# A two-layer encoder trunk: the last two weight slots by token halves, the final norm's weights multiplied in earlier, the first slot in two halves

**Profiler page.** The page is one execution under the profiler, slowest core; times in us unless marked ns, Lnnn a source line. Parts: engine busy times, 40 slices in busy tenths (PEclk is TensorE's granted clock), DMA queues, the critical chain, the costliest instruction groups (busy, mean ns, idle before and its releaser), DMA issues.

```text
span 2305.2 us, 31124 instructions
## 1 busy us (share of the span) xinstructions
PE 2265.2 (98%) x11429; PEld 1907.0 (83%) x11429; DVE 1760.0 (76%) x1882; ACT 1291.7 (56%) x1655; POOL 289.6 (13%) x409
## 2 busy tenths in 40 slices
PE   8999999999999999999999999999999999999997
PEld 6888888788788888788889999998788888888886
DVE  5777777766888888888875564657788888888885
ACT  5555545537566666566555334335665665665663
POOL 4444555510000000000000000000000000000000
PEclk9999999999999999999999999999999999999999
DMA  9555555456679678678746555556686787787754
GB/s 259 165 152 158 148 162 146 147 165 217 201 237 267 198 238 267 200 238 272 198 159 209 183 183 182 184 183 225 189 262 198 234 277 201 225 283 205 221 173 153
DMA packets 324322, 470.49 MB, mean 204 GB/s; under 512 B 13258, under 2 KB 144627, under 8 KB 318707
## 3 DMA queue, kind: packets, MB, share of 16 engines
q1 hardware_dynamic: 318114, 424.92, 56.5%
q0 software_dynamic: 6048, 44.04, 10.3%
q10 hardware_dynamic: 48, 0.02, 0.0%
HBM read 422.79 MB, written 2.10 MB: 184 GB/s over the span
## 4 chain that ended last, share of the span: by engine, by line
PE 80%; DVE 6%; POOL 6%; issue 5%; ACT 2%; SPq 1%; DMA 0%; POOLq 0%; DVEq 0%; ACTq 0%
PE pair L432 15%; PE pair L436 15%; PE pair L434 14%; PE m L1076 7%; PE m L1081 7%; PE m L1079 7%; DVE raw L1776 3%; PE pair L459 3%; PE pair L455 3%; PE pair L457 3%; DVE w_lo L523 2%; POOL raw L765 2%; PE m L459 1%; PE m L457 1%; PE m L455 1%
## 5 line engine op out<-in xcount | busy, mean ns | idle before, releaser
L519 ACT ACTIVATE w_hi<-raw 128x1024 fp32r<-128x1024 f32 x648 | 663.8, 1055 | 497.0 <-DVE raw L1776 238.5
L523 DVE TENSOR_TENSOR w_lo<-raw,w_hi 128x1024 fp32r<-128x1024 f32 x648 | 764.8, 1221 | 210.1 <-ACT w_hi L519 207.9
L411 DVE TENSOR_TENSOR w_lo<-raw,w_hi 128x1024 fp32r<-128x1024 f32 x320 | 400.2, 1267 | 284.2 <-ACT w_hi L400 283.4
L400 ACT ACTIVATE w_hi<-raw 128x1024 fp32r<-128x1024 f32 x320 | 337.1, 1059 | 458.3 <-PE pair L436 289.7
L432 PE MATMUL pair<-w_hi,yT_hi 128*128 128x512 f32 x1280 | 506.6, 396 | 1.0 <-DVE h L1539 0.9
L436 PE MATMUL pair<-w_hi,yT_lo 128*128 128x512 f32 x1280 | 499.3, 390 | 0.0
L434 PE MATMUL pair<-w_lo,yT_hi 128*128 128x512 f32 x1280 | 498.7, 390 | 0.0
L432 PEld LDWEIGHTS pair<-w_hi,yT_hi 128*128 128x128 f32 x1280 | 240.5, 188 | 53.8 <-issue 4.3
L436 PEld LDWEIGHTS pair<-w_hi,yT_lo 128*128 128x128 f32 x1280 | 240.2, 188 | 51.4
L434 PEld LDWEIGHTS pair<-w_lo,yT_hi 128*128 128x128 f32 x1280 | 240.7, 188 | 48.1
L432 PE MATMUL pair<-w_hi,xT_hi 128*128 128x512 f32 x640 | 255.0, 398 | 0.0
(11 more groups left out here) (168 smaller groups left out, 3116.5 us busy)
## 6 DMA issues: line engine op xcount, KB each, us to landing
raw<-in_mlp_w_up SPq DMA_DIRECT2D x128, 1024.0 KB, 7.0
raw<-in_mlp_w_down SPq DMA_DIRECT2D x256, 512.0 KB, 6.5
raw<-in_ab_w_in SPq DMA_DIRECT2D x256, 256.0 KB, 3.9
raw<-in_conv_w_in SPq DMA_DIRECT2D x48, 1024.0 KB, 5.2
raw<-raw POOLq DMA_DIRECT2D x42, 1024.0 KB, 8.7
raw<-in_ab_w_out SPq DMA_DIRECT2D x64, 256.0 KB, 4.3
raw<-in_conv_w_out SPq DMA_DIRECT2D x16, 1024.0 KB, 5.1
h<-in_x SPq DMA_DIRECT2D x4, 512.0 KB, 6.1
```

Of the source, the lines that this page charges most:

```text
L400: nc.scalar.activation(w_hi[:, ring], raw[:, slot, 2 * k:2 * k + 2], ACT.Copy).then_inc(hi_ready, 1)
L411: nc.vector.tensor_tensor(w_lo[:, ring], raw[:, slot, 2 * k:2 * k + 2], w_hi[:, ring].bitcast(F32), ALU.subtract).then_inc(lo_ready, 1)
L519: nc.scalar.activation(w_hi[:, entry % HALVES], src, ACT.Copy).then_inc(hi_ready, 1)
L523: nc.vector.tensor_tensor(w_lo[:, entry % HALVES], src, w_hi[:, entry % HALVES].bitcast(F32), ALU.subtract).then_inc(lo_ready, 1)
```

**Timings so far.**

| what | value |
|---|---|
| median of three executions | 2307.1 us (2304.25 to 2307.37) |
| profiled execution, its own time | 2307.18 us |
| span of the profiled execution | 2305.2 us |
| TensorE busy | 2265.2 us, 98% of the span |
| VectorE busy | 1760.0 us, 76% |
| ScalarE busy | 1291.7 us, 56% |
| GpSimd busy | 289.6 us, 13% |
| granted TensorE clock, mean | 0.995 |
| HBM read / written | 422.79 MB / 2.10 MB |
| chain that ended last, by engine | PE 80%, DVE 6%, POOL 6%, issue 5%, ACT 2% |

**Task.**

```python
def rms_norm(x, g):
    xf = x.astype(jnp.float32)
    y = xf * lax.rsqrt(jnp.mean(xf * xf, axis=-1, keepdims=True) + EPS)
    return (y * g.astype(jnp.float32)).astype(x.dtype)

def diff_hgrn_mixer(xn, w_in, w_out, lam_p, subln_g, lb_table, hgrn_g, layer):
    B, T, _ = xn.shape
    proj = xn @ w_in
    ...
    return jnp.concatenate([oa, ob], axis=-1) @ w_out

def sq_relu_mlp(xn, w_up, w_down):
    return jnp.square(jax.nn.relu(xn @ w_up)) @ w_down

def reference(x, mix_norm_g, mlp_norm_g, final_norm_g, ab_w_in, ab_w_out, diff_lambda,
              diff_subln_g, hgrn_lb, hgrn_norm_g, conv_w_in, conv_w, conv_w_out,
              mlp_w_up, mlp_w_down):
    h = x                                    # (1, 256, 2048) float32
    for l in range(DEPTH):                   # 2 layers
        j = l // 2
        hn = rms_norm(h, mix_norm_g[l])
        if l % 2 == 0:
            h = h + diff_hgrn_mixer(hn, ab_w_in[j], ab_w_out[j], diff_lambda[j],
                                    diff_subln_g[j], hgrn_lb, hgrn_norm_g[j], l)
        else:
            h = h + short_conv_mixer(hn, conv_w_in[j], conv_w[j], conv_w_out[j])
        hn = rms_norm(h, mlp_norm_g[l])
        h = h + sq_relu_mlp(hn, mlp_w_up[l], mlp_w_down[l])     # w_down: (8192, 2048)
    return rms_norm(h, final_norm_g)
```

**Patch.** The last two slots (`D6`, `D7`) are run for token tile 0 first, over all four entries, and then for tile 1 (`last_down`). The final norm's weights are fetched with a transfer ahead of the last round's remaining weight slots; VectorE multiplies each finished block of `h` by them into `hg` (`times_gain`), and after the last block each token tile has its own sum, power and scaling by `rstd`: two blocks on VectorE, two on ScalarE. Stores go out from both queues. At the start the first slot's two halves land on different semaphores, TensorE runs the first half's products ahead of the transposes of block 1, and the parameter transfers stand behind slot 3's.

```diff
--- before.py
+++ after.py
@@ -233,6 +233,9 @@
 
         part_1 = blk[:, 0]
 
+        fin_g = raw[:, 0]
+        hg = raw[:, 2:4]
+
         pair = [pb(f"pair{i}", [P, NT, 512]) for i in range(2)]
         m01 = pb("m01", [P, 2, 512])
         m23 = pb("m23", [P, 2, 512])
@@ -245,6 +248,7 @@
 
 
         landed = [sem(f"landed{i}") for i in range(RAW)]
+        first_half = sem("first_half")
         hi_ready = sem("hi_ready")
         lo_ready = sem("lo_ready")
         w_used = sem("w_used")
@@ -278,9 +282,14 @@
         u_ready = sem("u_ready")
         cv_step = sem("cv_step")
         cv_hi, cv_lo = sem("cv_hi"), sem("cv_lo")
+
+
+        fin_product = sem("fin_product")
         fin_added = sem("fin_added")
         fin_rows = sem("fin_rows")
-        fin_ready = sem("fin_ready")
+        fin_gain = sem("fin_gain")
+        fin_rstd = sem("fin_rstd")
+        fin_dve, fin_act = sem("fin_dve"), sem("fin_act")
         stored = sem("stored")
 
         mix_pe = Steps(sem("mix_pe"), ["gateT", "qkT", "hqT", "S0", "S1", "diag", "G0", "aT", "G1",
@@ -376,23 +385,31 @@
                 sp.dma_start(raw[:, slot], src).then_inc(landed[slot], 16)
                 return
             for q in range(pieces):
-                sp.dma_start(raw[:, slot, q], src(q)).then_inc(landed[slot], 16)
+                sp.dma_start(raw[:, slot, q], src(q)).then_inc(
+                    first_half if isinstance(base, int) and base == 0 and q < 2 else landed[slot], 16)
 
         def landed_at(base, step, i):
 
 
             each, before = (64, 0) if base < MLP0_AT else (16, 48 * (MLP0_AT // RAW))
             uses = ring_at(base) // RAW + 1
+            if raw_at(base) == 0:
+
+                before -= 32
             return i * (each * step // RAW) + (each * uses + before)
 
         def split_hi(eng, base, step, i, ks=(0, 1)):
             if base >= TOTAL:
                 return
             slot = raw_at(base)
-            if 0 in ks:
+            if base == 0:
+                eng.wait_ge(first_half, 32)
+            elif 0 in ks:
 
                 eng.wait_ge(landed[slot], landed_at(base, step, i))
             for k in ks:
+                if base == 0 and k == 1:
+                    eng.wait_ge(landed[0], landed_at(0, 0, 0))
                 ring = (2 * base + k) % HALVES
                 if 2 * base + k >= HALVES:
 
@@ -524,6 +541,10 @@
                                     w_hi[:, entry % HALVES].bitcast(F32), ALU.subtract
                                     ).then_inc(lo_ready, 1)
 
+        def store(eng, tt, cb):
+            eng.dma_start(out[0, tt * P:(tt + 1) * P, cb * 512:(cb + 1) * 512], hg[:, tt, cb]
+                          ).then_inc(stored, 16)
+
         block = ctx.enter_context(nc.Block())
 
 
@@ -552,7 +573,7 @@
                                  x[0].rearrange("(t p) n -> p t n", p=P)[:, :, p * 512:(p + 1) * 512]
                                  ).then_inc(x_in[p], 16)
                 load(sp, p, 0, 0, head_columns(p // 4, p % 4, 0), 4)
-                if p == 1:
+                if p == 3:
                     parameter_loads()
             with sp.Fori(0, HEADS - 1) as i:
                 for p in range(8):
@@ -626,6 +647,10 @@
                     load_block(r + 1, "B22", slot_of(at, r, "P2"))
                     load_down(r + 1, 0)
                     load_down(r + 1, 1)
+                if layer:
+                    sp.wait_ge(lo_ready, 2 * slot_of(at, ROUNDS - 1, "P2") + 4)
+                    sp.dma_start(fin_g, final_norm_g.rearrange("(a c n) -> a c n", a=1, n=512)
+                                 .broadcast_to([P, 4, 512])).then_inc(fin_rows, 16)
                 for m in range(2, 8):
                     load_down(ROUNDS, m)
 
@@ -658,15 +683,10 @@
             mlp(MLP1_AT, 1)
 
 
-            sp.wait_ge(lo_ready, 2 * (TOTAL - 4) + 2)
-            sp.dma_start(raw[:, 0], final_norm_g.rearrange("(a c n) -> a c n", a=1, n=512)
-                         .broadcast_to([P, 4, 512])).then_inc(fin_rows, 16)
-            for cb in range(CB):
-                for tt in range(NT):
-
-                    sp.wait_ge(fin_ready, cb * NT + tt + 1)
-                    sp.dma_start(out[0, tt * P:(tt + 1) * P, cb * 512:(cb + 1) * 512],
-                                 h[:, tt, cb * 512:(cb + 1) * 512]).then_inc(stored, 16)
+            for tt in range(NT):
+                for half in range(2):
+                    sp.wait_ge(fin_dve, 2 * tt + half + 1)
+                    store(sp, tt, half)
             sp.wait_ge(stored, 16 * CB * NT)
 
 
@@ -843,7 +863,14 @@
                                         ALU.mult).then_inc(u_ready, 1)
             rstd_of(3)
             mlp(MLP1_AT, 1)
-            rstd_of(4)
+            for tt in range(NT):
+                mean = meansq[:, tt:tt + 1]
+                pool.wait_ge(fin_rstd, 3 * tt + 1)
+                nc.gpsimd.tensor_scalar(mean, mean, 1.0 / D, EPS, ALU.mult, ALU.add
+                                        ).then_inc(fin_rstd, 1)
+                pool.wait_ge(fin_rstd, 3 * tt + 2)
+                nc.gpsimd.tensor_tensor(rstd[:, 4, tt:tt + 1], mean, minus_half[:, 0:1], ALU.pow
+                                        ).then_inc(fin_rstd, 1)
 
 
         def gain_transpose_pe(n, cb):
@@ -869,7 +896,6 @@
 
             if n == 0 and j == 0:
                 gain_transpose_pe(0, 0)
-                gain_transpose_pe(0, 1)
             if j:
 
                 if j < 3:
@@ -1011,6 +1037,11 @@
                         before_slot(0, j)
                     if (c, j) == (0, 3):
                         transpose_parameters()
+                    if (c, j) == (0, 0):
+                        head_product(c, j, 0, 0, 0, 0, (0,))
+                        gain_transpose_pe(0, 1)
+                        head_product(c, j, 0, 0, 0, 0, (1,))
+                        continue
                     head_product(c, j, 4 * c + j, 0, 0, 0)
 
             pe.wait_ge(par_act, 2)
@@ -1095,6 +1126,32 @@
                         pe.wait_ge(c_lo, made(layer, r - 1, last[half]))
                     multiply(pe, slot_of(at, r, f"D{m}"), 0, 0, y_at, yT_hi, yT_lo,
                              8 * ((r - 1) % 2) + 4 * half, pair[cb % 2], m % 2 == 0, m % 2 == 1)
+
+                def last_down():
+
+                    cb = CB - 1
+                    pe.wait_ge(pair_read[cb % 2], before + 2 * (ROUNDS - 1) + cb // 2)
+                    for tt in range(NT):
+                        for n in range(4):
+                            m, k = 6 + n // 2, n % 2
+                            entry = 2 * slot_of(at, ROUNDS, f"D{m}") + k
+                            if tt == 0:
+                                pe.wait_ge(lo_ready, entry + 1)
+                            for q in range(2):
+                                kt = 8 * ((ROUNDS - 1) % 2) + 4 * half_of(ROUNDS, m) + 2 * k + q
+                                end = n == 3 and q == 1
+                                nc.tensor.matmul(pair[cb % 2][:, tt], y_at(yT_hi, kt, tt),
+                                                 w_hi[:, entry % HALVES, q],
+                                                 start=n == 0 and q == 0, stop=False)
+                                nc.tensor.matmul(pair[cb % 2][:, tt], y_at(yT_hi, kt, tt),
+                                                 w_lo[:, entry % HALVES, q], start=False, stop=False)
+                                mm = nc.tensor.matmul(pair[cb % 2][:, tt], y_at(yT_lo, kt, tt),
+                                                      w_hi[:, entry % HALVES, q],
+                                                      start=False, stop=end)
+                            if tt == 0 and n == 3:
+                                mm.then_inc(fin_product, 1)
+                            if tt == 1:
+                                mm.then_inc(w_used, 1)
 
                 def turn(r, c):
 
@@ -1134,6 +1191,10 @@
                 for m in range(8):
                     if layer == 0 and m >= 4 and m % 2 == 0:
                         gain_transpose_pe(2, m // 2 - 2)
+                    if layer == 1 and m >= 6:
+                        if m == 6:
+                            last_down()
+                        continue
                     down(ROUNDS, m)
 
             mlp(MLP0_AT, 0, 1)
@@ -1495,7 +1556,18 @@
 
                 eng.wait_ge(pair_read[cb % 2], PAIR_MLP1 - 1 + cb // 2)
                 squares(4, (cb,))
-            squares(4, (CB - 1,), fin_added)
+            for tt in range(NT):
+                eng.wait_ge(sq_done, (4 * CB + CB - 1) * NT + tt)
+                eng.wait_ge(fin_added, tt + 1)
+                nc.scalar.activation(junk, h[:, tt, (CB - 1) * 512:], ACT.Square,
+                                     accum_out=sumsq[:, tt, CB - 1:CB]).then_inc(sq_done, 1)
+                eng.wait_ge(fin_rstd, 3 * tt + 3)
+                for half in range(2):
+                    nc.scalar.activation(hg[:, tt, 2 + half], hg[:, tt, 2 + half], ACT.Copy,
```

(49 more changed lines are left out.)

**Estimate beforehand.** TensorE, busy 98% of the span with unchanged matmuls, was taken as the bound, so only start and end could move: -4.9 us at the end + 0.2 at the start = -4.7, giving 2302.4 us, range 2299.8 to 2304.8.

**After the run.** The kernel needs nearly the same time, 0.25% less.

The kernel takes 2300.95 us (median of 15; 2299.2 to 2303.62) beside 2307.01 us of the kernel before on the same chips: ratio 0.9975, 95% interval [0.9968, 0.9982], by that ratio 5.8 us less (4.2 to 7.4). The profiled execution took 2302.0 us, its span 2300.3 us. TensorE is busy for 2265.2 us as before.

What follows compares the result with a forecast made beforehand.

Steps and rivals of the forecast that it cites:

- the stores were near their limit: End: 2.10 MB flowed at 330 to 390 GB/s; only 1.05 MB is left behind the last product, about 2.9 us.
- The sum of the end: Stretch from the last product to the span's end: 4.9 us less, the end at 2300.3 us.
- rstd near 2295.1 us: Behind tile 1's last product: one add, one square, the sum, one power of 0.71; rstd 1.4 us sooner than 2296.55.
- the scaling 1.3 us: End, after rstd: four blocks scaled on two engines in about 1.3 us instead of 5.39 for eight.
- first data at 2296.5 and last at 2299.4: Tile 1's stores: first data about 0.7 us after the first scaled block, 1.05 MB in about 2.9 us.
- end 2300.3: End of the span: the same 1.0 us after the last store data at 2299.4 us.
- a few tenths back: Start: the earlier transfer of block 2 of x and slot 2 wins back a few tenths of a us.
- the sum of the start: Start: nothing won by TensorE beginning near 10.8 instead of 10.47 us; in all 0 to +0.4 us.
- The early multiplications: Gain multiplies of the first three blocks fall where VectorE has idle time; nothing expected from them.
- extra 1 MB: Transfer of the norm's weights, counted as an extra 1 MB; nothing expected from it.

**Why the prediction was right on the end and wrong on the start.**

**The main cause.** The kernel became faster because the stretch from the last product to the end of the span went from 12.93 to 8.03 us, 4.90 us. With this part of the change alone, that stretch was 8.02 us and the kernel 4.8 us (2.8 to 6.9) faster; with the new start alone it was 12.96 us and the ratio 1.0001 [0.9992, 1.0010].

**What in it counts.** The prediction said that the stores were near their limit, and that what counts is half the bytes behind the last product. That is shown. With all else of the new end kept, but the last two slots run for both token tiles together, the stretch was 12.14 us: the scaling ended 2.8 us sooner than before, and the end came only 0.8 us sooner, because 2.10 MB still had to flow at about 370 GB/s. So 4.1 of the 4.9 us hang on the order by token tiles. The larger part of them is the halved bytes: data flowed for 3.0 us instead of 5.7. The rest is mostly the shorter chain of one tile: `rstd` was ready 2.68 us behind the last product instead of 3.76, and the first data went out 4.0 us behind it instead of 5.2. Early multiplication with the scaling on two engines is worth 0.6 us on top of that order: with the weights multiplied in late, on VectorE alone, the stretch was 8.62 us.

**The sum of the end.** It was forecast as 4.9 us and measured as 4.9. Term by term: rstd near 2295.1 us, measured 2294.95 (2294.39 + 0.56, since the power for one tile takes 0.56 us and not the 0.71 that was put in); the scaling 1.3 us, measured 1.33 on ScalarE beside 0.88 on VectorE; first data at 2296.5 and last at 2299.4, measured 2296.3 and 2299.3; end 2300.3, measured 2300.3. That the absolute times agree so well is luck in one respect: the last product came at 2292.27 us in both traces, and in the four other traces it lay 0.7 to 2.7 us earlier. What the forecast can claim is the 4.9 us behind it. Its rate of 330 to 390 GB/s was read a little too even (the slices before ran from 266 to 405), which cost nothing. The two blocks on VectorE cost 0.44 us each. The Trainium skill, "VectorE: DVE Perf Modes", section "Mode 2×_2P — use both read ports for one tensor", says that a float32 operation with one tensor can run at twice the rate of one with two; this trace agrees in direction, with 0.44 us for a block times a scalar beside 0.69 for a block times the weights, a ratio of 1.6. What this brought alone no run separates; it is a part of the 0.6 us above.

**The store rate.** The 1.05 MB of tile 1 took about 3.0 us, some 350 GB/s, single slices up to 417. The Trainium skill, "DMA: Bandwidth & Descriptors", section "Where 436 GB/s comes from", gives about 358 GB/s as the HBM side's limit for one core and says that this side binds a transfer between HBM and SBUF. By that figure 1.05 MB would take an estimated 2.9 us; the mean rate agrees. With this one core at work it was no ceiling, though: single slices lie above it, and so does the mean of about 370 GB/s with all 2.10 MB behind the last product.

**The start: a step that failed.** The prediction gave it a loss of 0 to 0.4 us, since TensorE would begin with a product at 10.8 us instead of with transposes at 10.47. It did, at 10.71. Up to slot 1 it comes out about as forecast, 0.44 us behind: slot 1's first product starts at 19.92 us instead of 19.48. The step that failed is the next one, that the earlier transfers give "a few tenths back". In this trace 1.1 us came back: slot 2's first product starts at 26.24 instead of 26.60, and slot 3's at 32.17 instead of 32.86. The prediction priced TensorE's first instructions, and not what held the next slots. In the kernel before ScalarE waited 5.27 us for slot 2, whose transfer stood behind the parameters, and then had its conversions, transposed copies and squares to do one after the other. These are its conversions of slots 2 and 3 before:

```profile
21.11 2.01 ACT L400 ACTIVATE w_hi<-raw 128x1024 fp32r<-128x1024 f32 x2 [5.27 <-DMA raw<-in_ab_w_in]
...
27.35 1.99 ACT L400 ACTIVATE w_hi<-raw 128x1024 fp32r<-128x1024 f32 x2
```

and after, where slots 1 and 2 are converted in one go:

```profile
17.43 3.92 ACT L417 ACTIVATE w_hi<-raw 128x1024 fp32r<-128x1024 f32 x4
...
25.59 2.00 ACT L417 ACTIVATE w_hi<-raw 128x1024 fp32r<-128x1024 f32 x2
```

ScalarE is 1.8 us ahead by slot 3. The wait of 0.28 us before slot 2's products, for VectorE's low part of `xT` that hangs on ScalarE's high part, is gone from TensorE. Counted up to the copy of head 0's second projection group (192 matrix products in), the four traces with the new start were 0.0 to 1.1 us ahead of the 61.4 us of both traces with the old one, the kernel after 0.7 us. So in this stretch the sum of the start had the wrong sign. Which of the three parts of the new start brings it (the split first slot, the later transposes, the later parameters) was not run apart; that it is the transfer of slot 2 rests on ScalarE's wait alone.

**What stays open.** How much of the start's lead reaches the end. The lead is almost whole at 461 us (0.58 of 0.69 us in the kernel after): from the copy to the end of TensorE's long wait there, all six traces took 399.9 to 400.1 us. What follows hides it. Behind that wait and two later ones the granted clock fell to 0.50 for a few microseconds in some executions and not in others, at 1.3 to 1.8 us each time; the kernels before and after both had it three times in their traces, where it happened to cost the kernel after 0.6 us more, and so both ended their last product at 2292.27 us. Of the 15 executions of the kernel after, seven took 2299.2 to 2299.6 us with a mean granted clock of 0.998, the others 2300.95 to 2303.6 with 0.996 or 0.997. The median fell by 5.8 us (4.2 to 7.4), 0.9 more than the 4.9 of the end. The start can account for that, but so can this scatter: the kernel before, 2307.01 us in the median of 15 executions here, had 2306.12 in 33 later ones. The new start's own timed run (0.1 us more, interval about 2 us either way) doesn't show a gain.

**The early multiplications.** That they and the fetch of the norm's weights cost nothing, as forecast, is seen in TensorE's stream: from 2200 to 2292 us it is busy for 92.00 of the 92 us in both kernels. The fetch is no extra 1 MB, as the prediction had it, but the old one moved forward: both kernels read 422.79 MB.

**On the size.** A gain just at 0.2% was forecast, with nearly equal chances for more and for less; 0.25% was measured, inside the range of 2299.8 to 2304.8 us. The prediction left open on which side of 0.2% it would fall, and the measured interval of 0.18 to 0.32% still reaches just across it.

**What to carry to other kernels.**

When the output is stored at the end and the transfers already run at full rate, cheaper arithmetic behind the last product buys little: count the bytes that can't leave before it, and reorder the last products so that a part of the output is complete early. Here half the output went out under the other half's products, at no cost in matmuls. At the start, look for the slot whose transfer holds the converting engine, not only for the first instruction of the busiest one. And before two single traces are compared by a microsecond or two, compare their granted clock stretch by stretch: here it alone changed the long middle by up to 3.4 us.

**What was not expected of the hardware.**

At the start matmuls followed one another by 0.43 us and then by 0.23 us, a ratio of 1.9, near that of the clock's two levels (1.2 and 2.4 GHz). The fast spacing came between 13.5 and 16.0 us in six traces, though TensorE's unbroken stream had begun between 10.47 and 10.79 us in all of them; the granted clock in the records reads 1.00 throughout, so this is read from the spacing of the starts. With the new start this moment decides how much is gained: a copy at 60.25 us where it came at 13.7, and at 61.35 where it came at 16.0. With the old start the wait behind slot 2 absorbed it: where the fast spacing came at 13.5 us instead of 14.4, TensorE waited 0.68 us there instead of 0.28.

The granted clock does show the other case: it fell to 0.50 right behind TensorE's three long waits (3.2, 2.7 and 2.7 us), but not every time. In the same three places six traces had it three times, three times, three times, once, once, and once for twice as long. The kernels' code is the same there, and why it fell in one execution and not in the next the traces don't show.
